# Order of the scalar engine's work where a feed-forward sublayer of the second block begins

### What is the reference?

```python
def rmsnorm_2(x, w):
    xf = x.astype(jnp.float32)
    y = xf * lax.rsqrt(jnp.mean(xf * xf, axis=-1, keepdims=True) + NORM_EPS)
    return (y * w.astype(jnp.float32)).astype(x.dtype)

def swiglu_2(x, w_in, w_out):
    g, u = jnp.split(x @ w_in, 2, axis=-1)
    return (jax.nn.silu(g) * u) @ w_out

# second_block, for each layer i
h = h + 0.5 * rmsnorm_2(swiglu_2(rmsnorm_2(h, gn[0]), ffn1_w_in[i], ffn1_w_out[i]), gn[1])
...
h = h + rmsnorm_2(m, gn[3])
h = h + 0.5 * rmsnorm_2(swiglu_2(rmsnorm_2(h, gn[4]), ffn2_w_in[i], ffn2_w_out[i]), gn[5])
```

### What does the change do?

In the branch of ScalarE's `boundary` for the eight feed-forward sublayers, the wait for tile 1 of the sublayer's output and the square of tile 1 are put ahead of the rounding of tile 0. Nothing else is changed, on this engine or another; the instructions are the same in number and size.

```diff
                     act.wait_ge(st.sem_of(f"{post}.y0"), st.at(f"{post}.y0"))
                     square(f"{post}.psq0", 4, Yt[:, 0, :])
                     hi(lead)
-                    to_h(p, 0)
                     act.wait_ge(st.sem_of(f"{post}.y1"), st.at(f"{post}.y1"))
                     square(f"{post}.psq1", 5, Yt[:, 1, :])
+                    to_h(p, 0)
                     act.wait_ge(vector_step, st.at(f"{prev}0"))
                     square(f"{p}.sq0", 0, x[:, 0, :])
                     to_h(p, 1)
```

### Where does the old version spend its time?

How to read it: one execution, slowest core, us unless ns; L and a number is a source line. 1 busy time by engine, 2 the same in 40 slices (tenths; PEclk the granted TensorE clock), 3 DMA queues, 4 the chain that set the end, 5 groups by cost and what they waited for, 6 DMA issues and landing times.

```text
span 2877.0 us, 45279 instructions
## 1 busy us (share of the span) xinstructions
PE 2665.0 (93%) x18569; PEld 2486.4 (86%) x18569; DVE 1697.5 (59%) x1894; ACT 1300.9 (45%) x1625; POOL 196.2 (7%) x331
## 2 busy tenths in 40 slices
PE   5879989799999898999999799999799999898998
PEld 4769988699999797998989699899789999898898
DVE  6667865665555665556556655555655555575654
ACT  3644346443533554434444543444453453464543
POOL 2210002000100111000000000000010000011000
PEclk9989999899999899999999999999899999998999
DMA  8638844375555333655554355465355555443453
GB/s 289 212 125 312 333 142 147 134 243 187 190 185 187 125 118 128 201 183 179 190 175 140 109 194 185 163 204 185 130 184 187 185 181 182 153 147 103 162 190 117
DMA packets 349161, 509.52 MB, mean 177 GB/s; under 512 B 9055, under 2 KB 302118, under 8 KB 344934
## 3 DMA queue, kind: packets, MB, share of 16 engines
q1 hardware_dynamic: 343216, 493.42, 50.9%
q0 software_dynamic: 3808, 11.66, 1.1%
q10 hardware_dynamic: 2006, 2.60, 0.3%
HBM read 505.80 MB, written 1.84 MB: 176 GB/s over the span
## 4 chain that ended last, share of the span: by engine, by line
PE 83%; DVE 7%; ACT 5%; issue 2%; DMA 1%; POOL 1%; DVEq 0%; ACTq 0%; POOLq 0%
PE B L526 18%; PE B L527 18%; PE B L528 18%; PE Y L526 9%; PE Y L528 8%; PE Y L527 8%; ACT w_hi L1253 2%; DVE w_lo L1758 2%; DVE h_lo L1821 1%; ACT junk L1264 1%; DVE tmp L1783 1%; DVE x L1786 1%; DMA raw<-in_w_ada 1%; DMA raw<-in_w_in 0%; ACT h_hi L1303 0%
## 5 line engine op out<-in xcount | busy, mean ns | idle before, releaser
L1758 DVE TENSOR_TENSOR w_lo<-raw,w_hi 128x2048 fp32r<-128x2048 f32 x425 | 966.7, 2276 | 466.1 <-ACT w_hi L1253 464.8
L1253 ACT ACTIVATE w_hi<-raw 128x2048 fp32r<-128x2048 f32 x425 | 804.7, 1897 | 582.6 <-PE B L528 531.7
L526 PE MATMUL B<-h_hi,w_hi 128*128 128x256 f32 x3712 | 1053.5, 284 | 10.7 <-DVE h_lo L1821 5.9
L527 PE MATMUL B<-h_lo,w_hi 128*128 128x256 f32 x3712 | 1049.0, 283 | 0.0
L528 PE MATMUL B<-h_hi,w_lo 128*128 128x256 f32 x3712 | 1048.6, 282 | 0.0
L526 PEld LDWEIGHTS B<-h_hi,w_hi 128*128 128x128 f32 x3712 | 706.1, 190 | 16.8 <-issue 13.4
L527 PEld LDWEIGHTS B<-h_lo,w_hi 128*128 128x128 f32 x3712 | 703.5, 190 | 4.1 <-issue 0.5
L528 PEld LDWEIGHTS B<-h_hi,w_lo 128*128 128x128 f32 x3712 | 704.9, 190 | 0.0
L526 PE MATMUL Y<-w_hi,a_hi 128*128 128x512 f32 x812 | 319.3, 393 | 0.9 <-DVE M L2279 0.5
L528 PE MATMUL Y<-w_hi,a_lo 128*128 128x512 f32 x812 | 318.6, 392 | 0.0
L527 PE MATMUL Y<-w_lo,a_hi 128*128 128x512 f32 x812 | 317.6, 391 | 0.0
(11 more groups left out here) (306 smaller groups left out, 2673.2 us busy)
## 6 DMA issues: line engine op xcount, KB each, us to landing
raw<-in_ffn_w_in SPq DMA_DIRECT2D x176, 1024.0 KB, 5.1
raw<-in_ffn_w_out SPq DMA_DIRECT2D x88, 1024.0 KB, 4.9
raw<-in_w_gate_up SPq DMA_DIRECT2D x44, 1024.0 KB, 5.1
raw<-in_hgrn_w_in SPq DMA_DIRECT2D x32, 1024.0 KB, 5.3
raw<-in_w_ada SPq DMA_DIRECT2D x24, 1024.0 KB, 5.3
M<-in_w_ada SPq DMA_DIRECT2D x24, 1024.0 KB, 7.5
raw<-in_w_down SPq DMA_DIRECT2D x22, 1024.0 KB, 5.0
raw<-in_w_in SPq DMA_DIRECT2D x14, 1024.0 KB, 5.5
```

The source lines that it names most:

```text
L526: pe.matmul(o, lh, rh, start=first, stop=False)
L527: pe.matmul(o, lh, rl, start=False, stop=False)
L1253: act.activation(w_hi[st.n % RING][:, 0:n], raw[st.r % RING][:, 0:n], ACT.Copy).then_inc(unit_rounded, 1)
L1758: dve.tensor_tensor(w_lo[s][:, 0:n], raw[st.r % RING][:, 0:n], w_hi[s][:, 0:n].bitcast(F32), ALU.subtract).then_inc(unit_split, st.step("" ...
```

### What were the times without the change?

| quantity | value |
|---|---|
| median of 3 runs | 2880.5 us (2877.11 to 2885.57) |
| the profiled execution | 2878.74 us, span 2877.0 us |
| TensorE busy (PE) | 2665.0 us, 93% |
| VectorE busy (DVE) | 1697.5 us, 59% |
| ScalarE busy (ACT) | 1300.9 us, 45% |
| GpSimd busy (POOL) | 196.2 us, 7% |
| chain that ended last | PE 83%, DVE 7%, ACT 5% |
| mean granted TensorE clock | 0.968 |

### Did it help?

Slower: a run takes 0.95% more time than it did.

| | before | after |
|---|---|---|
| median | 2882.35 us (2877.11 to 2885.57, 4 runs) | 2910.36 us (2909.94 to 2910.54, 4 runs) |
| profiled execution, span | 2877.0 us | 2908.1 us |
| mean granted clock, profiled execution | 0.968 | 0.963 |

The ratio is 1.0095, with a 95% interval from 1.0082 to 1.0108: 28.0 us slower (about 24 to 31 us by that interval), or 3.5 us for each of the eight boundaries.

What follows compares the result with a forecast made beforehand. TensorE was taken to bound the kernel, idling longer at each boundary for tile 0's rounded input. Eight boundaries at 1.94 us add 15.5 us to 2880.5 us: 2896 us, between 2890 and 2905 us.

Steps and rivals of the forecast that it cites:

- the first cost: At each of the eight boundaries, TensorE waits longer for tile 0's high part and remainder: 1.94 us each, 15.5 us in all.
- the later start: Tile 0's rounding on ScalarE starts 2.39 us later; after partial absorption, TensorE's first product moves from 2679.92 to 2681.86, by 1.94 us.
- The part that the vector engine's split had hidden: From rounding to first product, VectorE's weight split seemed to hold up the remainder: 2.81 us before, 2.36 us where VectorE is free.
- the other seven boundaries would resemble the last one: Waits for this remainder total 26.9 us over all boundaries, so the other seven should also lose 1.94 us each.
- Eight times 1.94 us is 15.5 us: The sum over the eight boundaries, all of it TensorE's idle time, added to 2880.5 us to give 2896 us.
- A loss of clock: A longer TensorE pause likely costs some granted clock; it only stretched the range upwards, with no size of its own.
- the earlier square of tile 1 would buy little: At the boundary, TensorE's next wait, 0.54 us, hangs on transposing and splitting tile 1, whose length does not change.

### Why was the prediction wrong?

The forecast was 2896 us, between 2890 and 2905 us, slower by 15.5 us; measured were 2910.4 us, slower by 28.0 us. The direction and the mechanism of the first cost were right, and a second cost was missing from the sum.

- The main cause: TensorE waits longer for tile 0's rounded input at each of the eight boundaries, 3.54 us instead of 1.53 to 1.72 us, and at seven of them it then runs at half clock for a while. The longer pauses cost 15.3 us in all. The 36 products from the pause to tile 1's transposes cost another 12.7 us: this stretch takes 5.8 to 7.0 us at seven boundaries, where it took 4.3 to 4.4 us at all eight before the change.
- The prediction derived the later start from the square's 1.20 us, the wait for tile 1's last product, and 2.36 us from rounding to first product without the vector engine's split in the way. It came to 1.94 us for each boundary. On average this held: 15.3/8 = 1.91 us. So close a match is partly luck. At the last boundary, from which it was worked out, the pause grew by 1.82 us, since the square held up the rounding by 1.01 us and not 1.20; at the others the old pause was shorter, and it grew by up to 2.01 us. The part that the vector engine's split had hidden was absorbed as said: from rounding to first product it took 2.44 us, and 2.81 us before.
- That the other seven boundaries would resemble the last one was taken from a total of 26.9 us of waits, of which only 13.0 us are these eight pauses. It held for the pause, 3.54 us at all eight. It did not hold for the clock: the first boundary kept the full clock, two had it at 0.57 and 0.59 over the stretch, five at 0.71 or 0.72. What the pause meets at one boundary and not at another, the runs did not show.
- The step that failed is the sum, "Eight times 1.94 us is 15.5 us": it counted the pause alone and left the products behind it at their old pace. A loss of clock was named, but only as something that "stretches the range upwards", to 2905 us; it stood in the sum at nothing, and it measured 12.7 us. At half clock the products start every 0.214 us (14 distances from 2710.50 to 2713.49 us) instead of every 0.117 us. About sixteen at that pace, as at the last boundary, cost 16 x 0.097 = 1.55 us, and the stretch there grew by 1.54 us. The page "TensorE: Matmul & The Clock Gate" of the Trainium skill, section "Back-to-back issue gap", gives N/1.2 ns as the gap of a product of N columns at the lower level, which for 256 columns is an estimate of 213 ns; this trace agrees, with 0.214 us.
- That a term was missing could have been read from the trace of the kernel before, though not its exact size. The longest of TensorE's 20 waits for such a remainder, 3.6 us, stands at a boundary that the change leaves alone, and it is almost the pause that the change makes. The products behind it ran at 0.56 of the clock:

```profile
1514.71 0.55 PE L526 MATMUL B<-w_hi,h_hi 128*128 128x256 f32 x1 [3.59 <-DVE h_lo L1821]
...
1514.70:1519.00 4.30, 4.29 (x22) 0.56 0.30 120
```

The first line is of the timeline, the second of the windows. Another pause, of 2.02 us, lies just ahead of that one, so it is not quite the same case; but six pauses of 2.93 us in the same trace were each followed by 0.51 to 0.59 of the clock over the next 6 us as well.

- That the earlier square of tile 1 would buy little held: TensorE's second wait at the boundary, for tile 1's remainder, stayed at 0.54 us.
- The two costs were separated on the chip. With 24 transposes whose product is used nowhere put into the pause of the changed kernel, all stretches ran at the full clock and the time was 2895.1 us, 14.7 us over the 2880.3 us of the kernel before in runs made beside it: the pause alone. The vector and scalar engines worked as in the changed kernel, so their work beside the products is not what slowed them. With twelve, which left 2.2 us of idle time, four of the eight stretches were slow and the time was 2903.0 us. The same twelve in the kernel before changed nothing (2878.9 us, ratio 0.9996), so the filling itself has no price.
- Of the change's two halves, the wait for tile 1's last product brings 0.85 us of the added pause and the square 1.06 us. With the wait alone moved the kernel took 2896.5 us, 17.2 us over the kernel before (2879.3 us in runs made beside it). By its trace its boundaries explain 12.3 us, and the rest, which lies where no instruction was changed, is open.

### What carries over to other kernels?

Where TensorE is the bound, work put ahead of what it waits for costs twice: the pause, and the products after it if the pause is long enough for the granted clock to fall. Before summing such a change, look in the windows of the same trace at what the clock did after pauses as long as the new one, as it could be read here after the one of 3.59 us; a pause that is harmless at 1.6 us need not be at 3.5. Matrix work whose result is not used, put into the pause, is a cheap test of how much of a loss is clock: here it left 14.7 of the 28.0 us.

### What did the runs show of the hardware?

- Pauses and what TensorE's granted clock did after them, eight boundaries each: with 1.53 to 1.72 us of idle time (the kernel before) none was followed by the lower clock, with 2.48 us (the wait alone moved) three, with 3.54 us (the change) seven. With transposes ahead of the rest of the pause, 2.23 us of idle time were followed by it at four and 0.92 us at none. The length of the pause does not settle it alone: equal pauses of 2.48 us went either way.
- The lower clock can begin some products after the pause ends: at the last boundary of the changed kernel the second to sixth product still started about 0.12 us apart. It can also begin in the pause: at the two boundaries with 0.57 and 0.59 over the stretch the granted clock was 0.50 before the first product (1860.50 to 1861.30 us at one of them).
- The vector engine's normalising of tile 1 runs beside the slow products (2710.34 to 2712.92 us), and a reader could take it for their cause; with 24 transposes in the pause it runs beside products at full pace.
